# Recurrence decays as products of f over a doubling tree, in place of logarithm, prefix sum and exponentials

### What does this kernel compute?

```python
h = rmsnorm(x, norm_w)
z = h @ w_in
f = lb + (1.0 - lb) * sigmoid(hf)            # decay of each token and key, in (0, 1)
# S_t = diag(f_t) S_{t-1} + k_t v_t^T,  o_t = S_t^T q_t
q, k, v = silu(hq), 1.0 - f, hi
o_a = hgrn2_chunked(q, k, log(f), v)
o_a = rmsnorm(o_a, hgrn_norm_w) * silu(hg)
```

### Which lines change?

Every product of f over an aligned block of 2, 4, ... 128 tokens is computed by VectorE in a tree (`first_factors`). The query factors `qf` and key factors `kb` are kept in one buffer each and widened in place from level to level: the later half of each block of q, and the earlier half of each block of k, is multiplied by one value of the tree, broadcast over the half block. The levels run from small blocks to large ones. Since `kb` is overwritten, ScalarE copies the early keys of a level into `k_lv` first (`early_keys`); the level product reads the queries of its level from `qf` with a stride. The final `qf` and `kb` stand for the former `q_in` and `k_out`. Logarithm, prefix sum, the exponentials and their tensors go, and the load of `reset`.

The transposes of k and v and the mean squares are done in halves through one bank, some of them in the middle of a slot, after 12 of its 24 matmuls; the state update moves to the slots of the next head. The projection chunk of hg becomes the last of a head.

The core of the diff:

```diff
-LEVELS = (64, 32, 16, 8, 4, 2)
+SPANS = (2, 4, 8, 16, 32, 64)
...
-        cols += [hf + P * h, hq + P * h, hi + P * h, hg + P * h, gates + P * h, gates + D_MODEL + P * h]
+        cols += [hf + P * h, hq + P * h, hi + P * h, gates + P * h, gates + D_MODEL + P * h, hg + P * h]
...
+        def spans_f(m):
+
+            return span_f[:, SPAN_AT[m]:SPAN_AT[m] + (SEQ >> m)]
 
...
+            def project(n, s, hf, ks=range(KT)):
+
                 t = slice(HALF * hf, HALF * (hf + 1))
-                for k in range(KT):
+                for k in ks:
+                    if k == 0:
+                        if hf == 0:
+                            pe.wait_ge(w_lo_done, n + 1)
+                        pe.wait_ge(z_taken[hf], 1 if isinstance(n, int) and n == 2 else n)
                     nc.tensor.matmul(z_ps[hf][:], w_hi[s][:, k, :], h_hi[:, k, t], start=k == 0, stop=False)
                     nc.tensor.matmul(z_ps[hf][:], w_hi[s][:, k, :], h_lo[:, k, t], start=False, stop=False)
                     last = nc.tensor.matmul(z_ps[hf][:], w_lo[s][:, k, :], h_hi[:, k, t], start=False, stop=k == KT - 1)
-                last.then_inc(z_made[hf], 1)
+                if k == KT - 1:
+                    last.then_inc(z_made[hf], 1)
 
...
                 else:
+                    span = SPANS[j - 2] if j >= 2 else 1
+                    pe.wait_ge(k_lv_done, i * 7 + j)
+                    if j >= 2:
+                        pe.wait_ge(lv_done, i * N_FACTOR + (j - 1))
                     for a in range(NB // 2):
-                        if j == 1:
-                            k_side = k_even[:, P * a:P * a + P]
-                            q_side = qq[:, 2 * P * a:2 * P * a + 2 * P].rearrange("p (n two) -> p n two", two=2)[:, :, 0]
-                        else:
-                            k_side, q_side = k_lv[j % 2][:, P * a:P * a + P], q_lv[j % 2][:, P * a:P * a + P]
-                        last = nc.tensor.matmul(dst[:, P * a:P * a + P], k_side, q_side, start=True, stop=True)
+                        q_tok = (qq if j == 1 else qf)[:, 2 * P * a:2 * P * a + 2 * P].rearrange("p (n two l) -> p n two l", two=2, l=span)
+                        last = nc.tensor.matmul(dst[:, P * a:P * a + P], k_lv[j % 2][:, P * a:P * a + P], q_tok[:, :, int(j >= 2), :], start=True, stop=True)
                 last.then_inc(lvl_made, 1)
...
+            def k_transposes(i, hf):
+
+                if hf == 0:
+                    pe.wait_ge(lv_done, i * N_FACTOR + N_FACTOR)
+                    pe.wait_ge(v_taken, i * 2 + 2)
+                else:
+                    pe.wait_ge(kt_taken, i * 2 + 1)
+                for c in range(4 * hf, 4 * hf + 4):
+                    last = nc.tensor.transpose(pa[:, 0, P * (c % 4):P * (c % 4 + 1)], kb[:, P * c:P * c + P], ident[:])
+                last.then_inc(kt_made, 1)
+
...
+            def hgrn_cur(i, slot, middle):
+
+                if middle:
+                    if slot == 9:
+                        v_transposes(i, 1)
+                    return
+                if slot == 4:
                     level_product(i, 0)
                     level_product(i, 1)
-                elif slot >= 6:
-                    level_product(i, slot - 4)
...
+                elif 5 <= slot <= 10:
+                    level_product(i, slot - 3)
+                if slot == 8:
+                    v_transposes(i, 0)
+                if slot == 11:
+                    k_transposes(i, 0)
...
+            def hgrn_tail(i, slot, middle):
+
+                if middle:
+                    if slot == 0:
+                        k_transposes(i - 1, 1)
+                    if slot == 5:
+                        mean_square(i, 1)
+                    return
+                if slot == 0:
+                    pe.wait_ge(kt_taken, i * 2)
+                    if not isinstance(i, int) or i > 1:
+                        pe.wait_ge(on_done, i - 1)
                     for c in range(NB - 1):
                         last = nc.tensor.matmul(pc[:, c // 4, P * (c % 4):P * (c % 4 + 1)], k_tok[:, c, :], vv[:, c, :], start=True, stop=True)
                     last.then_inc(upd_made, 1)
-
...
+                if slot == 4:
+                    mean_square(i, 0)
...
             def hgrn(i, prev, cur):
                 for slot in range(2 * HG_CHUNKS):
-                    if cur:
-                        if not first(i) or slot >= 4:
-                            project(i * HG_CHUNKS + slot // 2, slot // 2 % 2, slot % 2)
-                        hgrn_cur(i, slot)
-                    if prev:
-                        hgrn_tail(i, slot)
+                    for part_of in range(2):
+                        if cur and (not first(i) or slot >= 4):
+                            project(i * HG_CHUNKS + slot // 2, slot // 2 % 2, slot % 2, range(4 * part_of, 4 * part_of + 4))
+                        if prev:
+                            hgrn_tail(i, slot, part_of == 0)
+                        if cur:
+                            hgrn_cur(i, slot, part_of == 0)
 
...
+            def early_keys(i, j):
+
+                span = SPANS[j - 2] if j >= 2 else 1
+                if j == 1:
+                    act.wait_ge(k_done, i + 1)
+                    if not first(i):
+                        act.wait_ge(lvl_made, i * N_UNIT_HG)
+                else:
+                    act.wait_ge(lv_done, i * N_FACTOR + (j - 1))
+                    if j >= 3:
+                        act.wait_ge(lvl_made, i * N_UNIT_HG + j - 1)
+                early = (kk if j == 1 else kb)[:].rearrange("p (a b n two l) -> p a b n two l", b=2, two=2, l=span, n=64 // span)
+                to = k_lv[j % 2][:].rearrange("p (a n two l) -> p a n two l", two=2, l=span, n=64 // span)
+                for b in range(2):
+                    last = nc.scalar.activation(to[:, :, :, b, :], early[:, :, b, :, b, :], ACT.Copy)
+                last.then_inc(k_lv_done, 1)
 
...
                 if slot == 3:
...
-                if slot == 4:
-                    norm_ln(i)
+                if slot == 5:
+                    norm_ln(i, 0)
+                if slot == 6:
+                    norm_ln(i, 1)
                     norm_exp(i)
 
-            evacs = ((ff, ACT.Sigmoid), (qq, ACT.Silu), (vt, ACT.Copy), (gg, ACT.Silu), (gate[0], ACT.Sigmoid), (gate[1], ACT.Sigmoid))
+            evacs = ((ff, ACT.Sigmoid), (qq, ACT.Silu), (vt, ACT.Copy), (gate[0], ACT.Sigmoid), (gate[1], ACT.Sigmoid), (gg, ACT.Silu))
 
...
+            def first_factors(i):
+
+                dve.wait_ge(k_done, i + 1)
+                if not first(i):
+                    dve.wait_ge(kt_made, i * 2)
+                to, k, f = (t[:].rearrange("p (a b n two) -> p a b n two", b=2, two=2, n=P // 2) for t in (kb, kk, ff))
+                for b in range(2):
+                    nc.vector.tensor_copy(to[:, :, b, :, 1 - b], k[:, :, b, :, 1 - b])
+                nc.vector.tensor_tensor(to[:, :, 0, :, 0], k[:, :, 0, :, 0], f[:, :, 0, :, 1], ALU.mult)
+                nc.vector.tensor_tensor(to[:, :, 1, :, 1], k[:, :, 1, :, 1], f[:, :, 1, ::-1, 1], ALU.mult).then_inc(kb_done, 1)
+                for m in range(1, 8):
+                    below = (ff[:] if m == 1 else spans_f(m - 1)).rearrange("p (n two) -> p n two", two=2)
+                    if m > 1:
+                        dve.wait_ge(span_done, i * 7 + m - 1)
+                    nc.vector.tensor_tensor(spans_f(m), below[:, :, 0], below[:, :, 1], ALU.mult).then_inc(span_done, 1)
+
+            def query_factors(i):
+
+                for s in range(2):
+                    dve.wait_ge(z_taken[s], i * HG_CHUNKS + 2)
+                if not first(i):
+                    dve.wait_ge(pv_made, i)
+                dve.wait_ge(span_done, i * 7 + 1)
+                to, q, f = (t[:].rearrange("p (n two) -> p n two", two=2) for t in (qf, qq, ff))
+                nc.vector.tensor_tensor(to[:, :, 0], q[:, :, 0], f[:, :, 0], ALU.mult)
+                nc.vector.tensor_tensor(to[:, :, 1], q[:, :, 1], spans_f(1).rearrange("p (n one) -> p n one", one=1)[:, :, 0], ALU.mult).then_inc(lv_done, 1)
+
+            def wider_factors(i, m):
+
+                span = 1 << m
+                dve.wait_ge(span_done, i * 7 + m)
+                dve.wait_ge(lv_done, i * N_FACTOR + m)
+                each = spans_f(m).rearrange("p (n two one) -> p n two one", two=2, one=1)
+                sides = lambda t: t[:].rearrange("p (n two l) -> p n two l", two=2, l=span)
+                late = sides(qf)[:, :, 1, :]
+                k = kb[:].rearrange("p (a b n two l) -> p a b n two l", b=2, two=2, l=span, n=64 // span)
+                by = spans_f(m).rearrange("p (a b n two one) -> p a b n two one", b=2, two=2, one=1, n=64 // span)
+                dve.wait_ge(k_lv_done, i * 7 + m + 1)
+                for b, sibling in ((0, by[:, :, 0, :, 1]), (1, by[:, :, 1, ::-1, 1])):
+                    early = k[:, :, b, :, b, :]
```

(206 more changed lines are left out.)

107 lines of the change are left out of this document (18 added, 89 removed).

### Where does the old version spend its time?

How to read it: one execution, slowest core, us unless ns; L and a number is a source line. 1 busy time by engine, 2 the same in 40 slices (tenths; PEclk the granted TensorE clock), 3 DMA queues, 4 the chain that set the end, 5 groups by cost and what they waited for, 6 DMA issues and landing times. The chain is left out here.

```text
span 1496.2 us, 20950 instructions
## 1 busy us (share of the span) xinstructions
PE 1477.5 (99%) x7856; PEld 1259.4 (84%) x7856; DVE 860.9 (58%) x1393; ACT 712.8 (48%) x885; POOL 33.3 (2%) x39
## 2 busy tenths in 40 slices
PE   7999999999999999999999999999999999999998
PEld 5888888888888888888888888888888888888987
DVE  6746555474646364657963577357735875634523
ACT  5747565565647474654633444344434445411211
POOL 0100000000000000001400000000000000000000
PEclk9999999999999999999999999999999999999999
DMA  5121112121121212112313212321232134333602
GB/s 218 43 71 57 53 46 70 56 70 44 54 70 56 70 42 70 56 50 77 99 58 85 64 37 87 86 70 30 86 85 71 31 106 142 113 120 110 257 29 85
DMA packets 35521, 116.85 MB, mean 78 GB/s; under 512 B 6200, under 2 KB 6520, under 8 KB 35448
## 3 DMA queue, kind: packets, MB, share of 16 engines
q1 hardware_dynamic: 35456, 115.94, 23.8%
HBM read 83.21 MB, written 20.02 MB: 69 GB/s over the span
## 5 line engine op out<-in xcount | busy, mean ns | idle before, releaser
L700 PE MATMUL z_ps<-h_hi,w_hi 128*128 128x512 f32 x1376 | 545.1, 396 | 0.6 <-ACT zz L1207 0.6
L702 PE MATMUL z_ps<-h_hi,w_lo 128*128 128x512 f32 x1376 | 536.6, 390 | 0.0
L701 PE MATMUL z_ps<-h_lo,w_hi 128*128 128x512 f32 x1376 | 536.0, 390 | 0.0
L702 PEld LDWEIGHTS z_ps<-h_hi,w_lo 128*128 128x128 f32 x1376 | 258.3, 188 | 54.9
L700 PEld LDWEIGHTS z_ps<-h_hi,w_hi 128*128 128x128 f32 x1376 | 258.7, 188 | 51.5 <-issue 1.5
L701 PEld LDWEIGHTS z_ps<-h_lo,w_hi 128*128 128x128 f32 x1376 | 258.8, 188 | 49.7
L1357 DVE TENSOR_TENSOR w_lo<-w_stage,w_hi 128x1024 fp32r<-128x1024 f32 x89 | 109.4, 1229 | 215.3 <-ACT w_hi L1035 215.1
L1044 ACT ACT_TABLE_LOAD x61 | 78.3, 1283 | 74.6 <-PE z_ps L702 73.8
L1149 ACT ACTIVATE pt<-pb 128x512 f32<-128x512 f32 (+1 forms) x80 | 43.5, 543 | 119.3 <-PE pb L853 118.9
L1035 ACT ACTIVATE w_hi<-w_stage 128x1024 fp32r<-128x1024 f32 x89 | 93.8, 1054 | 0.4
L870 PE MATMUL pc<-pt,vb 128*128 128x128 f32 x560 | 77.6, 279 | 1.2 <-ACT pt L1149 1.2
(11 more groups left out here) (270 smaller groups left out, 2221.4 us busy)
## 6 DMA issues: line engine op xcount, KB each, us to landing
w_stage<-w_in SPq DMA_DIRECT2D x88, 512.0 KB, 3.4
z_swap<-zz SPq DMA_DIRECT2D x96, 128.0 KB, 2.3
gate_d<-gate SPq DMA_DIRECT2D x16, 512.0 KB, 4.5
x_in<-x SPq DMA_DIRECT2D x8, 512.0 KB, 8.3
o_a_d<-o_a SPq DMA_DIRECT2D x8, 512.0 KB, 4.7
w_stage<-w_a SPq DMA_DIRECT2D x8, 512.0 KB, 4.1
cos_t<-gate_d SPq DMA_DIRECT2D x8, 512.0 KB, 4.5
sin_t<-gate_d SPq DMA_DIRECT2D x8, 512.0 KB, 3.9
```

Of the source, the lines that this page charges most:

```text
L700: nc.tensor.matmul(z_ps[hf][:], w_hi[s][:, k, :], h_hi[:, k, t], start=k == 0, stop=False)
L701: nc.tensor.matmul(z_ps[hf][:], w_hi[s][:, k, :], h_lo[:, k, t], start=False, stop=False)
L702: last = nc.tensor.matmul(z_ps[hf][:], w_lo[s][:, k, :], h_hi[:, k, t], start=False, stop=k == KT - 1)
```

### How long did it take before?

| what | value |
|---|---|
| time, median of 3 runs | 1497.68 us |
| profiled execution: its own time on the trace, the span | 1496.2 us |
| TensorE busy, whole span | 1477.5 us (99%) |
| VectorE busy, whole span | 860.9 us (58%) |
| ScalarE busy, whole span | 712.8 us (48%) |
| TensorE busy in each of the four stretches of 150 us between 75 and 675 us (recurrence) | 150.00 us |
| VectorE busy in these stretches | 82.00, 79.88, 81.52, 90.18 us |
| ScalarE busy in these stretches | 87.60, 88.50, 84.48, 90.23 us |
| granted TensorE clock in these stretches | 1.00 |
| one ScalarE table load (L1044) | 1283 ns |
| TensorE's longest wait (for the load of x at the start) | 7.6 us |

### What was predicted before the run?

The prediction took TensorE to bound the kernel in the recurrence. Its terms, 0 + 1 + 0.5 + 0.5 = 2 us, less some 0.5 us of boundary waits, gave 1499.2 us, range 1495.5 to 1507.

### Faster or slower?

The kernel now needs 0.57% more time.

The changed kernel takes 1506.22 us (median; 1506.04 to 1507.08) beside 1497.76 us (1497.54 to 1497.92) before: slower, ratio 1.0057 with a 95% interval of 1.0042 to 1.0071, or 8.5 us.

The account below looks back on a forecast made before the run.

Parts of the forecast that it names:

- TensorE bounds the recurrence: Recurrence, 75 to 675 us: TensorE busy for all 150.00 us of every stretch, VectorE and ScalarE each little over half.
- nothing removed from VectorE and ScalarE comes off the path: Recurrence: removing logarithm, prefix sum, seven exponentials per head and most of ScalarE's table loads counts 0 us.
- The strided queries: Level products on TensorE, six wider levels reading qf with a stride: at most 3.1 us over 384 matmuls, likely a third.
- Splitting the slots: TensorE's slots, split by half transposes and mean squares that cost as much as whole ones: 0.5 us in all.
- waits at the boundaries: Boundary waits, place not specified further: some 0.5 us taken off the sum.
- the count of no more than 1 us of waits in all: New waits, as each level hangs on the one before through ScalarE's copy: no more than 1 us in all.
- the tightest slot inside the loop: Seventh slot: 4.8 us of ScalarE's work fits in 5.54 us of projection, with 0.7 us to spare.
- The way to the slower side: VectorE and ScalarE chain overruns by about 1 us in two slots of each of eight heads: 16 us, 1514 us.

### Why the range held and the sum missed

The main cause of the loss is one wait at the seam between recurrence and attention. The change sends the mean square of a head through one bank in two halves, so the second half waits until ScalarE has taken the logarithm of the first. In the loop over heads that wait costs nothing. For the last head, the tail runs beside the first attention slots, where ScalarE has copies and an evacuation in front of the logarithm: TensorE stands still for 6.2 us, then runs 8 matmuls at half speed, 8.1 us in all. With both halves sent to two banks without the wait, and everything else of the change kept, the kernel took 1498.88 us instead of 1506.22; with the old recurrence and that split alone it took 1506.33.

- The sum came to 1499.2 us, with 0.66 for a time within 0.2% of the kernel before, and that did not come. That 1506.22 lies inside the range up to 1507 is luck: the 8.1 us of the seam stand in none of its terms.
- That TensorE bounds the recurrence and that nothing removed from VectorE and ScalarE comes off the path was right. They work 84 and 131 us less, TensorE is busy for 150.00 us of each 150 as before, and with the wait taken out the change gains nothing (ratio 1.0007, 0.9998 to 1.0016).
- The strided queries were given 1 us, 3.1 at most. They cost nothing: 274 ns a matmul as for contiguous ones, and 0.80 to 0.82 us for eight of them in a row, as before. The 1 us came from a mean of 282 ns for queries at stride 2, beside 274 for contiguous ones, which was read as a price of the stride. The median is 275 ns in both groups; the mean is raised by the first matmul of eight, which took up to 331 ns, so the rows gave no price for a stride at all.
- Splitting the slots was given 0.5 us in all, which was too little. The heads follow each other at 81.38 us instead of 81.12, which makes 1.8 us over seven heads. In one head TensorE turns from a small piece back to the projections 12 times instead of 8, and in either kernel the first matmul after such a turn stands 0.31 to 0.32 us before the next one, where others stand 0.23. By these distances the four turns make some 0.4 us a head, the other matmuls of the projections some 0.2 us (0.228 us apart instead of 0.227), and the small pieces take 0.4 us less. Why the matmuls stand further apart is not shown, and no run took the splitting alone away. By the first attention slot some 0.9 us are left of the 1.8, worked out from the start of that slot (668.49 after, 668.62 before), the first projections (17.67 and 16.90) and the 1.8 us of transposes and state updates that after the change come later. The first head got shorter by the rest; 0.5 us of that is a wait for VectorE's scores that is gone, as much as the prediction took off for waits at the boundaries.
- The step that failed is the count of no more than 1 us of waits in all, of which 0.5 us went into the sum: one wait of 6.2 us stood in its place. The count was taken from the tightest slot inside the loop, where 4.8 us of ScalarE's work had 5.54 us of room. That slot did hold: the work took 4.63 us, and no wait of TensorE is recorded from 75 to 675 us. But the tail of the eighth head was never walked through ScalarE's order in the attention slots, though the diff moves a wait there. The trace of the kernel before shows what was to come: the logarithm there ran at 710.01, long after its product at 694.55, and TensorE did not wait for it.
- The way to the slower side was named as an overrun in two slots of each head, 16 us. The sign was right and the place was wrong: one wait in one slot.
- The fall of the clock with the wait had no term. It cost 1.75 us by the trace; with TensorE kept busy during the wait, by matmuls whose result is not read, the time fell by 2.1 us to 1504.15.

One bank for both halves makes TensorE depend on how soon ScalarE comes to the first half. The Trainium skill, "PSUM — Partial Sum Buffer", section "Engine vs sequencer instructions", says that ScalarE's queue is strictly first in, first out; the trace agrees: the logarithm's input stood ready from about 702, and it began, with its table load, at 708.83, after all that precedes it in the program. With it one place earlier in ScalarE's program the wait was 1.97 us and the kernel took 1501.24 us.

### What carries over to other kernels?

When work is taken off engines that have room, ask what new waits the bounding engine gets in return, and walk each one through the program of the engine that ends it, in the loop and once more in the first and last pass, where other work stands in the queue. A result that was read late without harm becomes a wait as soon as its buffer is used again. Sending two halves through one bank saves a bank and buys a wait on the reader; here two banks removed it, and the reader's instruction placed ahead of part of its other work cut it from 6.23 to 1.97 us.

### What did the runs show of the hardware?

After 6.23 us of idle time TensorE's matmuls of 512 columns started 0.43 us apart instead of 0.23, for 8 matmuls, and the granted clock over 711 to 715 us was 0.55 in the mean: mostly the lower of its two levels, 1.2 GHz, and then 2.4 GHz again. So the long wait cost 1.75 us beyond itself. After idle times of 1.97 us and of 0.35 us the traces show the clock at 1.00 and no slow matmuls. For the 1.97 us that holds of the traced execution alone: in four of the nine executions of that kernel the mean clock was 0.998 instead of 1.000, and they took 1.7 us longer in the mean than the four with 1.000. What the clock did in them is not shown.

The Trainium skill, "TensorE: Matmul & The Clock Gate", Part 1, describes a gate that falls to half rate when the engine idles and opens again under activity; the distances of 0.43 and 0.23 us here agree with its two levels.

A moving operand read in runs of 2 to 64 floats with gaps of the same length cost a 128 x 128 matmul nothing (274 ns, as for contiguous ones). Single floats at stride 2 cost nothing either by the median (275 ns); only the first matmul of each eight was longer, up to 331 ns, and why is not shown.
